# Projection and attention in one program, with float32 queries and own keys ahead of the pairs and the pooling channels behind them

## What was changed

The two blocks become one function, `layer`. The queries, the core's own two key and value tiles and the meta tokens' are computed by plain float32 matmuls (VectorE multiplies the raw weights by the norm's gain in place; the own activations are used as loaded), in this order and ahead of the seven pairs. The pooling input comes last, its weights loaded behind those of the pairs and split by ScalarE and GpSimd; between its eight slices stand the eight score chunks of the first attention step, the first four over the half of the keys that is made first. The token ring has 3 places where it had 4, and the ring of input pairs has 3 where it had 4; the key and value weights stand in the third of these until they are split. The copy out of the pooling input follows the first step's maxima on VectorE, and the pooling windows follow it on GpSimd. The table of the exponential is loaded ahead of the first step.

The core of the diff (the rest removes the old `project`, of which the helpers for keys, values and rotation return unchanged but for their banks):

```diff
+def layer(nc, m, a):
+
+    X_RING, X_PAIRS, T_RING, QU_RING, U_RING = ROUNDED, 3, 3, 4, 4
+    OWN_PARTS, PART = 4, KT // 4
+    NORMS, KTURN = 6, 4
+    U = (6, 7, 2, 3)
+    ORDER = (0, CORES, *range(1, CORES))
+    TILES = (0, 1, NT, *range(CT, NT))
+    FIRST = 2
+    FIRST_BANKS = (0, 0, 0, 0, 4, 0, 4, 0)
+    FIRST_CHUNKS = (0, 2, 4, 6, 1, 3, 5, 7)
+        x_raw = m.w_raw[:, 0:2 * X_PAIRS].rearrange("p (s h) n -> p s (h n)", s=X_PAIRS).rearrange("p s (k n) -> p s k n", k=KT)
+        wkv_raw = x_raw[:, X_PAIRS - 1]
+        q_room = m.w_raw[:, 2 * X_PAIRS:RAW].rearrange("p s n -> p (s n)")
+        q_sb = q_room[:, 0:CT * DA].rearrange("p (t n) -> p t n", t=CT)
+        q_sq, q_rot = q_room[:, CT * DA:(CT + 1) * DA], q_room[:, (CT + 1) * DA:(CT + 2) * DA]
+        q_other = m.u_sb[:].rearrange("p g n -> p (g n)")[:, 0:DA]
+        o_room = m.o_sb[:].rearrange("p a n -> p (a n)")
+        k_tok = o_room[:, 0:2 * CT * DKV].rearrange("p (s t g n) -> p s t g n", s=2, t=CT, g=KV)
+        t1, t2 = o_room[:, 2 * CT * DKV:3 * CT * DKV], o_room[:, 3 * CT * DKV:4 * CT * DKV]
+        x_hi = m.rounded[:].rearrange("p s (k n) -> p s k n", k=KT)
+
+        wu_hi = [m.rounded[:, (k + 2) % U_RING, 0:DP] for k in range(U_RING)]
+        wu_lo = [m.rounded[:, (k + 2) % U_RING, DP:2 * DP] for k in range(U_RING)]
+
...
+            def load_qu(w):
+                if w >= 3 * QU_RING:
+                    sp.wait_ge(u_lo_done, w - 3 * QU_RING + 1)
+                elif w >= QU_RING:
+                    sp.wait_ge(q_used, w - QU_RING + 1)
+                sp.dma_start(qu_raw[:, w % QU_RING, :], a["w_qu"][w]).then_inc(qu_in[w % QU_RING], 16)
...
+            def load_tokens(n):
+                t, r = TILES[n], width(TILES[n])
+                if n >= T_RING:
+                    sp.wait_ge(ss_done, n - T_RING + 1)
+                sp.dma_start(x_tok[0:r, n % T_RING, :], a["x_tok"][t * P:t * P + r]).then_inc(tok_in[n % T_RING], 16)
+
+            def load_x(c):
+                if c == X_PAIRS - 1:
+                    sp.wait_ge(kv_done, len(tiles(0)) + len(tiles(1)))
+                    sp.wait_ge(wkv_lo_done, 2)
+                elif c >= X_PAIRS:
+                    sp.wait_ge(x_lo_even, c - X_PAIRS + 1)
+                    sp.wait_ge(x_lo_odd, c - X_PAIRS + 1)
+                sp.dma_start(x_raw[:, c % X_PAIRS], a["x_rest"][c]).then_inc(x_in[c % X_PAIRS], 16)
...
+            sp.dma_start(g_in[:], a["norm_mix"]).then_inc(g_in_in, 16)
+            for i in range(2):
+                load_own(i)
+                load_qu(2 * i)
+                load_qu(2 * i + 1)
+            load_own(2)
+            load_own(3)
+            load_wkv(0)
+            load_qu(4)
+            load_wkv(1)
+            for w in range(5, KT):
+                load_qu(w)
+            sp.dma_start(ident[:], a["ident"]).then_inc(const_in, 16)
+            for i, g in enumerate(("q_norm", "k_norm")):
+                sp.dma_start(g_qk[:, i, :], a[g].unsqueeze(0).broadcast_to([P, HD])).then_inc(const_in, 16)
+            load_tokens(0)
+            load_tokens(1)
+            load_tokens(2)
+            sp.dma_start(rope[:, 0:CT], a["rope"][:, 0:CT]).then_inc(rope_in[0], 16)
+            load_x(0)
+            load_tokens(3)
+            load_x(1)
+            load_tokens(4)
+            sp.dma_start(rope[:, CT:], a["rope"][:, CT:]).then_inc(rope_in[1], 16)
+            for c in range(2, REST):
+                load_x(c)
+                load_tokens(2 * c + 1)
+                load_tokens(2 * c + 2)
+            for n in range(2 * REST + 1, NKT):
+                load_tokens(n)
+            for w in range(KT, 2 * KT):
+                load_qu(w)
+            sp.wait_ge(kv_done, NKT)
+            sp.dma_start(corr[:], a["corr"]).then_inc(pool_in, 16)
+            sp.dma_start(wp_raw[:], a["w_pool"].rearrange("g p n -> p g n")).then_inc(pool_in, 16)
             for dst, src in ((m.g_mix, "mix_norm"), (m.g_ffn, "norm_ffn"), (m.g_final, "norm_final")):
                 sp.dma_start(dst[:], a[src]).then_inc(m.gains_in, 16)
+            sp.wait_ge(x_lo_even, REST)
+            sp.wait_ge(x_lo_odd, REST)
+            sp.wait_ge(q_post, CT)
             for w in range(RAW):
                 load_w(w)
             for w in range(RAW, W_TILES):
@@ -838,9 +430,85 @@
 
         @block.gpsimd
...
+            def split_u(k):
+                w = KT + k
+                pool.wait_ge(u_hi_done, k + 1)
+                pool.tensor_tensor(wu_lo[k % U_RING], qu_raw[:, w % QU_RING, :], wu_hi[k % U_RING].bitcast(F32),
+                                   ALU.subtract).then_inc(u_lo_done, 1)
...
+            for i in range(1, PAIRS):
+                key_gain(i - 1)
+                if 4 <= i + 1 < PAIRS:
+                    split_x(tiles(i + 1)[1])
+                split_values(i - 1)
+            split_u(0)
+            split_u(1)
+            key_gain(PAIRS - 1)
+            split_u(2)
+            split_values(PAIRS - 1)
+            for k in range(3, KT):
+                split_u(k)
+            pool.wait_ge(kv_done, NKT)
+            pool.wait_ge(u_lo_done, KT)
             pool.memset(k_one[HD:HD + 1].bitcast(F32), 1.0).then_inc(ones_set, 1)
             pool.wait_ge(ones_set, 1)
-            pooling_windows(pool, m, window_sums, corr, wp_raw, const_in, windows)
+            pool.wait_ge(m.u_ready, 6)
+            pooling_windows(pool, m, window_sums, corr, wp_raw, pool_in, windows)
...
+            def queries(k):
+                pe.wait_ge(wq_scaled, k + 1)
+                if k % PART == 0:
+                    pe.wait_ge(own_in[k // PART], 16)
+                for j in range(CT):
+                    last = pe.matmul(ps[:, j, :], m.x_own[:, k, j * P:(j + 1) * P], qu_raw[:, k % QU_RING, :],
+                                     start=k == 0, stop=k == KT - 1)
+                last.then_inc(q_used, 1)
+
+            def pool_input(k):
+                pe.wait_ge(u_lo_done, k + 1)
+                if k == 0:
+                    pe.wait_ge(xo_lo_done, KT)
+                    pe.wait_ge(rsb_copied, 1)
+                    pe.wait_ge(kv_copied, PAIRS)
+                for f in range(GROUPS):
+                    c = slice(f * P, (f + 1) * P)
+                    last = matmul3(pe, ps[:, U[f], 0:XO], wu_hi[k % U_RING][:, c], wu_lo[k % U_RING][:, c],
+                                   xo_hi[:, k, :], xo_lo[:, k, :], k == 0, k == KT - 1)
+                last.then_inc(u_used, 1)
+
+            def own_keys_values(i, j):
+                t, r = tiles(i)[j], tokens_of(i)
+                c0 = columns(t).start
+                for k in range(KT):
+                    if i == 0 and j == 0:
+                        pe.wait_ge(wkv_scaled, k + 1)
+                    last = pe.matmul(ps[0:r, 2 + i % 2, j * 2 * DKV:(j + 1) * 2 * DKV], m.x_own[:, k, c0:c0 + r], wkv_raw[:, k, :],
+                                     start=k == 0, stop=k == KT - 1)
+                last.then_inc(kv_done, 1)
+
+            def keys_values(i, j):
+                t, r = tiles(i)[j], tokens_of(i)
+                pe.wait_ge(x_lo_odd if j else x_lo_even, i - FIRST + 1)
+                if j == 0:
+                    pe.wait_ge(kv_copied, i - 1)
+                if i == FIRST and j == 0:
+                    pe.wait_ge(wkv_lo_done, 2)
+                for k in range(KT):
+                    last = matmul3(pe, ps[0:r, 2 + i % 2, j * 2 * DKV:(j + 1) * 2 * DKV], x_hi[:, x_slot(t), k, 0:r], x_lo[:, x_slot(t), k, 0:r],
+                                   wkv_hi[:, k, :], wkv_lo[:, k, :], k == 0, k == KT - 1)
+                last.then_inc(kv_done, 1)
+
...
+            def first_chunk(n):
+                h, half = FIRST_CHUNKS[n] // 2, FIRST_CHUNKS[n] % 2
+                if n == 0:
+                    pe.wait_ge(q_hi_done, 1)
+                    pe.wait_ge(tail_max, 1)
+                    pe.wait_ge(k_lo_done, PAIRS // 2 + 1)
+                elif n < HG:
+                    pe.wait_ge(chunk_max, n)
+                elif n == HG:
+                    pe.wait_ge(k_lo_done, PAIRS)
+                else:
+                    pe.wait_ge(chunk_max, n - 1)
+                for b in range(2):
+                    k0 = HALF * half + 512 * b
+                    last = pe.matmul(ps[:, FIRST_BANKS[n] + b, :], q_hi[:, 0, h * P:(h + 1) * P],
+                                     m.k_st[:, 0, k0:k0 + 512], start=True, stop=True)
+                last.then_inc(chunk_done, 1)
+
...
+            pe.wait_ge(m.consts_set, 2)
+            for k in range(KT):
+                queries(k)
+            for j in range(CT):
+                own_keys_values(0, j)
+            own_keys_values(1, 0)
+            norms()
+            for i in range(FIRST, PAIRS):
+                keys_values(i, 0)
+                turn_keys(i - 2)
+                keys_values(i, 1)
+            turn_keys(PAIRS - 2)
             turn_q(0, 0)
-            for c in range(CHUNKS):
-                score_chunk(0, 0, c)
-            score_tail(0, 0)
```

(207 more changed lines are left out.)

757 lines of the change are left out of this document (236 added, 521 removed).

## The computation

```python
def rmsnorm(x, g):
    xf = x.astype(jnp.float32)
    y = xf * lax.rsqrt(jnp.mean(xf * xf, axis=-1, keepdims=True) + EPS)
    return (y * g.astype(jnp.float32)).astype(x.dtype)
...
        h = rmsnorm(h_res, norm_mix[l])
        proj = h @ w_in[l]
        q = proj[..., :D_ATTN].reshape(B, L, N_HEADS, HEAD_DIM)
        k = proj[..., D_ATTN:D_ATTN + D_KV].reshape(B, L, N_KV_HEADS, HEAD_DIM)
        v = proj[..., D_ATTN + D_KV:D_ATTN + 2 * D_KV].reshape(B, L, N_KV_HEADS, HEAD_DIM)
        u = proj[..., D_ATTN + 2 * D_KV:]

        q = apply_axial_rope(rmsnorm(q, q_norm[l]), cos, sin)
        k = apply_axial_rope(rmsnorm(k, k_norm[l]), cos, sin)
        attn = rmsnorm(gqa_bidirectional(q, k, v), attn_out_norm[l])
        pool = rmsnorm(multiscale_pool(u, w_pool[l]), pool_scale[l])

        mixed = jnp.concatenate([attn, pool], axis=-1)
        h_res = h_res + mixed @ w_out[l]

        h = rmsnorm(h_res, norm_ffn[l])
        gu = h @ w_ffn_in[l]
        h_res = h_res + (jax.nn.silu(gu[..., :D_FF]) * gu[..., D_FF:]) @ w_ffn_down[l]

    return rmsnorm(h_res, norm_final)[:, N_META:]
```

## Baseline

| | |
|---|---|
| time, median of 2 runs | 465.87 us (464.19 to 467.55) |
| the profiled execution's own time | 464.61 us |
| its span, slowest core | 462.8 us (all cores 461.6 to 462.8) |
| TensorE busy, of the span | 421.4 us, 91% |
| VectorE, ScalarE, GpSimd busy | 65%, 57%, 37% |
| granted TensorE clock, mean | 0.944 to 0.953 |
| TensorE busy and clock in 0 to 20 us | 11.93 us, 1.00 |
| in 20 to 40 us | 14.30 us, 0.83 |
| in 80 to 100 us | 18.54 us, 1.00 |
| in 100 to 120 us | 12.06 us, 0.68 |
| in 120 to 140 us | 18.06 us, 0.64 |
| DMA in 0 to 20, 20 to 40, 40 to 60, 60 to 80 us | 206, 318, 337, 250 GB/s |
| ScalarE, a square of a token tile (L273), a split of an input tile (L65) | 1.05 us each |
| VectorE, the maximum of one score chunk (L1213) | 1.22 us |
| GpSimd, all pooling-window operations (L1403 to L1411) | about 18 us |
| TensorE's wait for split weights (`v_lo`, L389), before 112 us | 13.8 us in 3 waits |

### Its profile

The page is one execution under the profiler, slowest core; times in us unless marked ns, Lnnn a source line. Parts: engine busy times, 40 slices in busy tenths (PEclk is TensorE's granted clock), DMA queues, the critical chain, the costliest instruction groups (busy, mean ns, idle before and its releaser), DMA issues.

```text
span 462.8 us, 7401 instructions; the slowest of 8 cores (461.6 to 462.8 us)
## 1 busy us (share of the span) xinstructions
PE 421.4 (91%) x2888; PEld 379.1 (82%) x2888; DVE 301.6 (65%) x399; ACT 265.4 (57%) x443; POOL 169.0 (37%) x153
## 2 busy tenths in 40 slices
PE   3879969893899999999899799999999999999994
PEld 2669859892467677776599799999999999999993
DVE  5448668894869577766979775555655555555542
ACT  4487577924267788879965564444444444444440
POOL 0032878875773434445773221211211112112101
PEclk9979989996569999999999899999999999999995
DMA  7899987200850000000153655555565556552003
GB/s 200 240 311 335 339 309 210 74 1 22 203 165 0 1 0 2 0 1 0 46 167 120 199 143 193 182 183 186 185 194 187 189 194 186 182 184 93 2 1 91
DMA packets 20931, 63.87 MB, mean 138 GB/s; under 512 B 3072, under 2 KB 4096, under 8 KB 20000
## 3 DMA queue, kind: packets, MB, share of 16 engines
q1 hardware_dynamic: 20896, 63.40, 43.6%
HBM read 62.34 MB, written 1.05 MB: 137 GB/s over the span
## 4 chain that ended last, share of the span: by engine, by line
PE 60%; DVE 11%; issue 2%; ACT 1%; POOL 0%; ACTq 0%; DVEq 0%; POOLq 0%
PE ps L70 14%; PE ps L72 14%; PE ps L71 14%; DVE mx L1213 3%; PE ps L898 3%; PE ps L934 3%; PE ps L924 2%; DVE p_lo L787 2%; PE ps L925 2%; PE ps L935 2%; PE ps L936 2%; PE ps L1068 1%; DVE rounded L1256 1%; DVE v_hi L1256 1%; PE ps L887 1%
## 5 line engine op out<-in xcount | busy, mean ns | idle before, releaser
L875 POOL TENSOR_TENSOR silu<-silu,rs 128x256 f32<-128x256 f32 x22 | 31.1, 1412 | 150.8 <-ACT silu L1188 150.8
L787 POOL TENSOR_TENSOR p_lo<-probs,p_hi 128x512 fp32r<-128x512 f32 (+1 forms) x29 | 38.4, 1324 | 49.0 <-ACT p_hi L65 49.0
L1086 ACT ACTIVATE probs<-ps 128x512 f32<-128x512 f32 (+1 forms) x68 | 40.7, 598 | 26.5 <-PE ps L925 25.7
L65 ACT ACTIVATE rounded<-ws_raw 128x1024 fp32r<-128x1024 f32 x33 | 34.7, 1056 | 26.8 <-PE ps L72 25.4
L1213 DVE TENSOR_REDUCE mx<-ps 128x1 f32<-128x1024 f32 x32 | 38.4, 1218 | 11.1 <-PE ps L898 11.1
L787 DVE TENSOR_TENSOR p_lo<-probs,p_hi 128x512 fp32r<-128x512 f32 (+1 forms) x39 | 30.5, 790 | 18.2 <-ACT p_hi L65 18.1
L65 ACT ACTIVATE p_hi<-probs 128x512 fp32r<-128x512 f32 (+1 forms) x68 | 42.3, 627 | 0.0
L70 PE MATMUL ps<-wkv_hi,rounded 128*128 128x256 f32 x112 | 32.6, 291 | 2.3 <-DVE x_lo L400 1.5
L65 ACT ACTIVATE k_st<-ws_raw 128x1024 fp32r<-128x1024 f32 x19 | 20.1, 1058 | 23.7 <-PE ps L72 23.7
L65 ACT ACTIVATE v_lo<-ws_raw 128x1024 fp32r<-128x1024 f32 x18 | 19.1, 1059 | 22.9 <-PE ps L72 22.9
L71 PE MATMUL ps<-wkv_lo,rounded 128*128 128x256 f32 x112 | 32.1, 287 | 0.0
(11 more groups left out here) (259 smaller groups left out, 1539.1 us busy)
## 6 DMA issues: line engine op xcount, KB each, us to landing
ws_raw<-in_w_stream SPq DMA_DIRECT2D x74, 512.0 KB, 4.4
x_tok<-in_x_tok SPq DMA_DIRECT2D x16, 512.0 KB, 11.0
ws_raw<-in_x_rest SPq DMA_DIRECT2D x7, 1024.0 KB, 16.9
ws_raw<-in_w_qu SPq DMA_DIRECT2D x16, 256.0 KB, 9.1
x_own<-in_x_own SPq DMA_DIRECT2D x4, 288.0 KB, 7.3
q_raw<-in_w_kv SPq DMA_DIRECT2D x2, 512.0 KB, 11.2
out_x<-y_out SPq DMA_DIRECT2D x3, 256.0 KB, 2.9
rope<-in_rope SPq DMA_DIRECT2D x1, 720.0 KB, 21.6
```

What stands on the lines that cost most here:

```text
L65: return act.activation(hi, src, ACT.Copy, scale=scale)
L787: subtract(p_lo[0:r, n % RING, :], probs[0:r, n % P_RING, :], p_hi[0:r, n % RING, :].bitcast(F32), ALU.subtract).then_inc(pool_lo_done if ...
L1086: act.activation(probs[0:r, n % P_RING, :], ps[0:r, 4 + (g + kt) % 2, :], ACT.Exp, scale=SCALE).then_inc(exp_done, 1)
```

## Timing with the edit

New time over old: 1.0513, so slower.

The changed kernel takes 489.4 us (median of 11 runs, 487.87 to 492.05), the kernel before beside it 465.52 us: a ratio of 1.0513, 95% interval 1.048 to 1.0546. The change makes it slower by 5%. In the profiled executions the slowest core's span grew from 462.8 to 487.3 us; over the eight cores it is 479.9 to 487.3 us where it was 461.6 to 462.8.

What follows compares the result with a forecast made beforehand. Before step 0 the kernel was taken as bound by weight DMA, the pairs' pipeline, then a chain of short steps. Gains of 8 (pairs), 6 to 7 (gap), perhaps 1 (clock), less 3 to 4 (windows): about 12 us, 454 us, range 442 to 463.

Steps and rivals of the forecast that it cites:

- a shift of pooling work out of the front into a gap: Before step 0: 2 MB of pooling weights and about 11 us of pooling matmuls move behind the last pair.
- The own tiles ready at 33 us, float32 at 0.435 us for 256 columns: Front, TensorE: queries and own keys need about 24 us in float32 against 18; last own tile at 33 us.
- The last pair at 78 us if undisturbed, at 6.25 us per pair from there: Pairs: from the last own tile at 33 us, 6.25 us per pair would put the last pair at 78 us.
- Turns of about 12 us through the short token ring, two or three of them: Pairs: rings of three cost two or three turns of about 12 us; pairs end at 93 to 97, 8 gained.
- The gap behind the last pair, from 24.6 to 18 us: Last pair matmul to first score of step 0: shrinks from 24.6 to about 18 us, 6 to 7 gained.
- The late windows, 3 to 4 us: Step 0: pooling windows, some 18 us on GpSimd, start with it and delay its low parts, 3 to 4 us lost.
- The strongest way to the other side: Pairs and step 0: two more turns and an 8 us stall by late windows eat the gain, ending at 467 us.
- the gains of the front and of the gap: Before step 0: 8 us from an earlier end of the pairs, 6 to 7 us from the shorter gap.

## Looking back

### Why the prediction was wrong

The forecast was 454 us, about 12 us faster, by a shift of pooling work out of the front into a gap. The kernel took 489.4 us where the kernel before took 465.52. The main cause of the slowdown is two queues in which something urgent was put behind something that waits or lasts: the token loads behind the load of a 1 MB pair, which the sync engine may not issue before a place is free (with their order turned alone, the pairs ended at 104.2 instead of 113.7 us), and GpSimd's low parts of the probabilities behind the pooling windows (with the windows' sums left out alone, step 0, the first attention step, took 23.4 instead of 31.6 us). With both edits the kernel took 473.23 us beside 474.64 us of the kernel before, a ratio of 1.0018 (0.9927 to 1.0109).

- **The own tiles ready at 33 us, float32 at 0.435 us for 256 columns.** About right: 24 such products took 10.63 us, 0.443 each, and ended at 35.4 us. Leaving half of them out didn't move the pairs' start or end, so the price of these didn't matter.
- **The last pair at 78 us if undisturbed, at 6.25 us per pair from there.** This is the step that failed first. It started the pairs when TensorE had the own tiles. But TensorE then stood for 9.96 us before the first pair and for 4.99 us before the first turning of keys, their transpose on TensorE (slowest core), because the copy and rotation of the own keys stood behind both query tiles on three engines; the medians are 46.0 and 56.5 us. With the 2.4 us of the own tiles that makes 17 us. Of the start 6.2 us ahead of the kernel before, 1.2 were left at the second pair. With the own keys taken ahead of the second query tile (and the tokens ahead of the pair) the start came back, to 38.0 and 50.2 us, but the last pair ended only 1.1 us earlier than with the tokens' order alone. TensorE waited for later keys in their place, and which limit lies there stays open.
- **Turns of about 12 us through the short token ring, two or three of them.** A turn is the loop from a pair's issue over the token tile behind it, its square and the split to the next pair's issue. Right in the path, and near in size: 13.3 us were measured from one pair's issue to the next, and 13.7 us for the turn behind it, from one turning of keys to the next (84.96 to 98.62). The cost was laid on the bytes of the pair ahead (7.5 us to landing, 8.31 and 8.68 measured), while the tokens' own place had been free for 13.2 us before they were issued. The sum still had the pairs ending at 93 to 97 us and so 8 us gained, because it laid these turns on a base that was 17 us too early; they end at 113.7, 10.2 lost. Its own terms, two or three turns of 12 in place of 6.25 on 78 us, give 89.5 to 95.3 us, so its figure isn't their sum. The two stretches of 48 matmuls at the slower clock, 7.8 instead of 5.9 us each, weren't in it either.
- **The gap behind the last pair, from 24.6 to 18 us.** Wrong in sign: 26.6 us. The estimate took the longest chain of key steps and maxima, and left out that TensorE must now do 96 pooling matmuls in the same stretch, part of them at half clock (0.24 us each until 131 us, later twelve in 1.76 us). TensorE is busy for 21.3 us of it where it was 14.4. With 54 of these matmuls left out the stretch fell by 3.2 us, and waits, key steps and maxima filled the rest.
- **The late windows, 3 to 4 us.** The mechanism was right and the size half: 7.5 us more in step 0, 8.2 given back without them. TensorE's wait was 7.2 us, and at its end the clock had fallen again to 1.2 GHz.
- **The strongest way to the other side** named just these two mechanisms and ended at 467 us, with a chance of 0.05 for a clear slowdown. By the prediction's own terms two more turns and 8 instead of 3.5 us for the windows cost 16 us and end at 470. It kept the gains of the front and of the gap whole; of the first 1.2 us were left at the second pair, and the second was a loss of 2.2.

### What to carry to other kernels

Work that becomes free for TensorE earlier gains little until every engine's own queue has it in the same order: here 6.2 us at the first pair were 1.2 at the second. Follow the first new item through ScalarE, VectorE and GpSimd before taking an earlier start for the sum. When a ring gets shorter, draw the loop "buffer free, issue, landing, use, buffer free" with everything that is issued, or still waits to be issued, ahead in the same queue. Here the order of issue alone was 9.5 us: with the rings of three kept, the pairs ended at 104.2 us, 0.7 behind the kernel before, once the token loads no longer stood behind a load that had to wait for its place. Work moved behind a stage boundary has to be looked up in what its engine owes in the next stage: the windows cost nothing when they began 9 us ahead of step 0, and 7.5 us when they began inside it.

### What the runs showed of the hardware

A wait of TensorE can cost more than its length: after the gap of 7.01 us before 84.96 us the granted clock was 0.50, and the next 48 matmuls took 7.8 instead of 5.9 us. On the slowest core this happened after four gaps of 4.99 to 9.96 us ahead of the last pair in the changed kernel (they end at 46, 57, 85 and 98 us) and after one of 4.59 us, ending at 63.55 us, in the kernel before.

The sync engine issues loads in program order, and a load whose place is free stands behind one that waits: between 55.7 and 69.2 us it issued nothing, though a token tile's place had been free since 56.4 us. A token tile issued just behind a 1 MB load took 8.31 us to land; the quickest took 4.0.

Plain float32 products of 256 columns cost 0.443 us each at full clock, where three fp32r matmuls take about 3 x 0.12 us (48 of them in 5.9 us), so about a fifth more on TensorE.
